# Layer 0's opening norm in eight pieces, later weight loads behind the tokens, and a last store in four parts

### What does this kernel compute?

```python
def rms_norm(x, g):
    xf = x.astype(jnp.float32)
    y = xf * lax.rsqrt(jnp.mean(xf * xf, axis=-1, keepdims=True) + EPS)
    return (y * g.astype(jnp.float32)).astype(x.dtype)

def pool_sgu_mixer(h, pool_buf, pos0, w_in, pool_maps, pool_scale, sgu_w, sgu_b, sgu_g, w_out):
    z = h @ w_in
    xa = z[..., :W_A]
    ga = z[..., W_A:2 * W_A]
    u = z[..., 2 * W_A:2 * W_A + W_B]
    v = z[..., 2 * W_A + W_B:2 * W_A + 2 * W_B]
    gb = z[..., 2 * W_A + 2 * W_B:]
    ...
    vn = rms_norm(v, sgu_g)
    yb = u * chunk_spatial_mix(vn, sgu_w, sgu_b) * jax.nn.silu(gb)
    out = jnp.concatenate([ya, yb], axis=-1) @ w_out

def reference(...):
    for i in range(DEPTH):
        hp = rms_norm(xp, norm_mix_g[i])
        ...
        xp = xp + op
        kp, vp = memory_kv(mem_prompt, norm_mem_g[i], w_k[i], w_v[i])
        xp = xp + cross_attend(rms_norm(xp, norm_xattn_g[i]), kp, vp, w_q[i], w_o[i])
    y_prompt = rms_norm(xp, norm_final_g)
```

### What was edited?

The first norm of layer 0 goes by eight pieces of x of 128, 128, 256, 256, 256, 512, 256 and 272 columns, loaded in this order. The first two are normed ahead of the v tiles, the squarings of the third too; tables place the squarings, sums and factors of the others between v tiles, and their scalings come in groups of four or eight chunks. Narrow pieces have four buffers for their squares. The weight units behind the first four are issued only when the last piece of x has landed. ScalarE does one small logarithm early. In layer 2 the scalings of the last block are split over v tiles 1 and 2. The last block of the result is stored in four parts, each as its chunks are scaled.

```diff
+FIRST = [(0, 128), (128, 128), (256, 256), (512, 256), (768, 256), (1024, 512), (1536, 256), (1792, 256 + NS)]
...
-        SQ = sb("SQ", [128, 2, 1024], BF16)
+        SQF = sb("SQF", [128, 2176], BF16)
...
-        FIRST = {1: (1, 0), 2: (1, 1), 4: (2, 0), 5: (2, 1), 7: (3, 0), 8: (3, 1), 10: (4, 0), 11: (4, 1),
-                 13: ("mem", 0), 14: ("mem", 1)}
+        def span(n, b):
+
+            if n == "mem":
+                return 0, 256
+            return FIRST[b] if n == 0 else BLK[b]
+
+        def piece(n, ti):
+            return [0, 1, 2, 2, 3, 3, 4, 4, 5, 5, 5, 5, 6, 6, 7, 7, 7][ti] if n == 0 else block_of(ti)
+
+        def pair_slots(n, b):
+            return 4 if span(n, b)[1] <= 272 else 2
+
+        def squares(n, b, p):
+            width = span(n, b)[1]
+            o = p % pair_slots(n, b) * (1024 if pair_slots(n, b) == 2 else 2 * width)
+            return SQF[:, o:o + 2 * width].rearrange("p (a c) -> p a c", a=2)
+
+
+
+        SUMS = {0: [(2, (0, 1, 2, 3))], 2: [(3, (0, 1, 2, 3))], 3: [(4, (0, 1, 2, 3))], 5: [(5, (0, 1))], 6: [(5, (2, 3))],
+                8: [(6, (0, 1, 2, 3))], 10: [(7, (0, 1, 2, 3))], 12: [("mem", (0, 1, 2, 3))]}
+        SQUARES = {1: (3, (0, 1, 2, 3)), 2: (4, (0, 1, 2, 3)), 4: (5, (0, 1)), 5: (5, (2, 3)), 7: (6, (0, 1, 2, 3)),
+                   9: (7, (0, 1, 2, 3)), 11: ("mem", (0, 1, 2, 3))}
+        SCALES = {0: 2, 2: 3, 3: 4, 6: 5, 8: 6, 10: 7, 12: "mem"}
+        CHUNKS = {0: (2, 0, 8), 2: (3, 0, 8), 3: (4, 0, 4), 4: (4, 4, 8), 6: (5, 0, 4), 7: (5, 4, 8), 8: (6, 0, 4), 9: (6, 4, 8),
+                  10: (7, 0, 4), 11: (7, 4, 8)}
...
-                q.wait_ge(*T.at("h", 2 * i, block_of(ti)))
+                q.wait_ge(*T.at("h", 2 * i, piece(2 * i, ti)))
...
                 if i == 0:
                     for p in range(4):
                         norm_pair(0, 0, p)
+                    for p in range(4):
+                        norm_pair(0, 1, p)
                 w = [weights() for _ in range(4)]
                 for ti in range(17):
                     v_proj(i, ti, w)
-                    if i == 0 and ti in FIRST:
-                        what, half = FIRST[ti]
-                        for p in (2 * half, 2 * half + 1):
+                    for what, pairs in SUMS.get(ti, []) if i == 0 else []:
+                        for p in pairs:
                             norm_pair("mem", 0, p) if what == "mem" else norm_pair(0, what, p)
...
             def square(n, b, p):
+                t0, width = span(n, b)
+                src = MEM[:, 2 * p:2 * p + 2, :] if n == "mem" else XP[:, 2 * p:2 * p + 2, t0:t0 + width]
                 if n == "mem":
-                    width, src = 256, MEM[:, 2 * p:2 * p + 2, :]
                     q.wait_ge(*T.at("mem loaded"))
+                elif n == 0:
+                    q.wait_ge(*T.at("x loaded", b))
                 else:
-                    width, src = BLK[b][1], XP[:, 2 * p:2 * p + 2, cols(b)]
-                    if n:
-                        tag, i = stage_before(n)
-                        q.wait_ge(*T.at("res", tag, i, 2 * p + 1, b))
-                    else:
-                        q.wait_ge(*T.at("x loaded", b))
-                if p % 2 in sq_free:
-                    q.wait_ge(*T.at(*sq_free[p % 2]))
-                act.activation(out=SQ[:, p % 2, 0:2 * width].rearrange("p (a c) -> p a c", a=2), in_=src, func=AF.Square).then_inc(
-                    *T.sig("act_done", "square", n, b, p))
-                sq_free[p % 2] = ("norm sum", n, b, p)
+                    tag, i = stage_before(n)
+                    q.wait_ge(*T.at("res", tag, i, 2 * p + 1, b))
+                ns = pair_slots(n, b)
+                if p >= ns:
+                    q.wait_ge(*T.at("norm sum", n, b, p - ns))
+                elif last_norm:
+                    pn, pb = last_norm[0]
+                    q.wait_ge(*T.at("norm sum", pn, pb, p + 2 if ns == 2 and pair_slots(pn, pb) == 2 else 3))
+                act.activation(out=squares(n, b, p), in_=src, func=AF.Square).then_inc(*T.sig("act_done", "square", n, b, p))
+                if p == 3:
+                    last_norm[:] = [(n, b)]
...
-                    for p in range(4):
-                        square(0, 0, p)
-                    norm_rs(0, 0)
-                    square(0, 1, 0)
-                    square(0, 1, 1)
+                    for b in range(3):
+                        for p in range(4):
+                            square(0, b, p)
+                        if b < 2:
+                            norm_rs(0, b)
...
                     if i and ti == 0:
                         norm_rs(2 * i, 4)
-                    if i == 0 and ti in FIRST:
-                        what, half = FIRST[ti]
-                        n, b = ("mem", 0) if what == "mem" else (0, what)
-                        if half == 0:
-                            square(n, b, 2)
-                            square(n, b, 3)
-                        else:
-                            norm_rs(n, b)
-                            if b in (1, 2, 3):
-                                square(0, b + 1, 0)
-                                square(0, b + 1, 1)
-                            elif b == 4:
-                                square("mem", 0, 0)
-                                square("mem", 0, 1)
+                    if i == 0 and ti in SCALES:
+                        norm_rs("mem", 0) if SCALES[ti] == "mem" else norm_rs(0, SCALES[ti])
+                    if i == 0 and ti in SQUARES:
+                        what, pairs = SQUARES[ti]
+                        for p in pairs:
+                            square("mem", 0, p) if what == "mem" else square(0, what, p)
...
+            act.activation(out=SN[:, 1:2], in_=EPSC[:], func=AF.Ln).then_inc(*T.sig("act_done", "table loaded"))
...
+                    h_all(0, 1)
                 for ti in range(17):
                     v_norm(i, ti)
-                    if i == 0 and ti in FIRST and FIRST[ti][1] and FIRST[ti][0] != "mem":
-                        h_all(0, FIRST[ti][0])
-                    if i and ti == 0:
-                        h_all(2 * i, 4)
+                    if i == 0 and ti in CHUNKS:
+                        b, c0, c1 = CHUNKS[ti]
+                        for kc in range(c0, c1):
+                            h_chunk(0, b, kc)
+                    if i and ti in (1, 2):
+                        for kc in range(4 * ti - 4, 4 * ti):
+                            h_chunk(2 * i, 4, kc)
                     if ti:
                         v_bias(i, ti - 1)
+                    if ti == 5:
+                        q.wait_ge(*T.at("sgu_w0 loaded", i))
+                        for g in range(4):
+                            dve.tensor_scalar(out=DG[:, g, :], in0=ident[0:16, 0:16], scalar1=WSC[:, g:g + 1], scalar2=None,
+                                              op0=ALU.mult).then_inc(*T.sig("dve_done", "sgu diag", i))
                 v_bias(i, 16)
...
+                if i == 0:
+                    q.wait_ge(*T.at("x loaded", 7))
                 load(MIXER_UNITS[i % 2] - 4)
...
             def x_load(b):
-                move("x_in%d" % b, ("x loaded", b), XP[:, :, cols(b)], x_d[:, :, cols(b)])
+                t0, width = FIRST[b]
+                move("x_in%d" % b, ("x loaded", b), XP[:, :, t0:t0 + width], x_d[:, :, t0:t0 + width])
 
             x_load(0)
             move("gains_in", ("gains loaded",), GV[:], gains_d)
+            x_load(1)
             even_loads(0)
-            for b in range(1, 5):
+            for b in range(2, 8):
                 x_load(b)
             move("mem_in", ("mem loaded",), MEM, mem_d)
...
-            for b in range(5):
+            for b in range(4):
                 q.wait_ge(*T.at("h", 2 * DEPTH, b))
                 move("y_out", ("y stored", b), y_d[:, :, cols(b)], XP[:, :, cols(b)])
+            for kc in range(0, 8, 2):
+                q.wait_ge(*T.at("h chunk", 2 * DEPTH, 4, kc + 1))
+                move("y_out", ("y stored", 4), y_d[:, kc:kc + 2, cols(4)], XP[:, kc:kc + 2, cols(4)])
```

More of the change, by code:

```diff
@@ L148, in build_program @@
         HD = sb("HD", [128, 2, 16], F32)
-        PS2 = sb("PS2", [128, 2, NS], F32)
         WSC = sb("WSC", [16, 4], F32)
@@ L152, in build_program @@
         PSA = st.enter_context(nc.psum_tensor("PSA", [128, 8, 512], F32))
+        SQ = SQF[:, 0:2048].rearrange("p (a c) -> p a c", a=2)
         EOb = EO[:].bitcast(BF16)
@@ L174, in build_program @@
         PT2 = SCR[:, 2640:3168]
-        POOLED = SQ[:].rearrange("p a (j c) -> p a j c", j=2)
+        PS2 = SCR[:, 3168:3200].rearrange("p (j s) -> p j s", j=2)
+        POOLED = SQ.rearrange("p a (j c) -> p a j c", j=2)
         CG = SCR[:, 0:1024].rearrange("p (a c) -> p a c", a=2)
@@ L187, in build_program @@
         MEM = PADS[:].bitcast(F32).rearrange("p (k m) -> p k m", k=8)
-        MNS = SQ[:].rearrange("p a c -> p (a c)").rearrange("p (k m) -> p k m", k=8)
```

(45 more changed lines are left out.)

### Where does the old version spend its time?

How to read it: one execution, slowest core, us unless ns; L and a number is a source line. 1 busy time by engine, 2 the same in 40 slices (tenths; PEclk the granted TensorE clock), 3 DMA queues, 4 the chain that set the end, 5 groups by cost and what they waited for, 6 DMA issues and landing times.

```text
span 3035.2 us, 48897 instructions; the slowest of 8 cores (3010.3 to 3035.2 us)
## 1 busy us (share of the span) xinstructions
PE 2803.3 (92%) x17584; PEld 1612.7 (53%) x17584; DVE 1638.7 (54%) x3147; ACT 982.5 (32%) x2065; POOL 189.1 (6%) x351
## 2 busy tenths in 40 slices
PE   3899998898999999998979999999889999999896
PEld 2655555544555555554456555554455555555543
DVE  2544586454656455564545347764546545556454
ACT  2411232453322022235523103245522312223452
POOL 0000001001000000000100000100100000000000
PEclk9899999998999999999989999999999999999998
DMA  9032344346312332283561213434632221326356
GB/s 223 3 71 54 50 79 77 64 81 114 56 29 36 49 50 49 50 105 66 98 132 36 43 32 74 84 63 85 109 65 46 39 49 39 67 49 79 69 108 159
DMA packets 79178, 214.71 MB, mean 71 GB/s; under 512 B 18944, under 2 KB 24192, under 8 KB 78752
## 3 DMA queue, kind: packets, MB, share of 16 engines
q0 software_dynamic: 48384, 173.04, 34.3%
q1 hardware_dynamic: 30560, 38.55, 4.9%
HBM read 364.95 MB, written 21.73 MB: 127 GB/s over the span
## 4 chain that ended last, share of the span: by engine, by line
PE 80%; DVE 7%; DMA 5%; ACT 4%; issue 3%; SPq 0%; DVEq 0%; POOL 0%; ACTq 0%; POOLq 0%
PE PSA L298 70%; PE PSA L364 2%; DMA WB<-w_in_c 2%; PE PSA L278 2%; PE PSA L488 2%; ACT YA L752 2%; DMA XP<-x 2%; DVE SCR L927 1%; DMA SCR<-cv 1%; DVE H L829 1%; PE PSA L467 1%; PE PSA L479 1%; ACT SQ L616 1%; DVE NM L1079 1%; PE PSA L504 1%
## 5 line engine op out<-in xcount | busy, mean ns | idle before, releaser
L298 PE MATMUL PSA<-H,WB 128*128 128x512 bf16 (+2 forms) x10240 | 1876.5, 343 | 29.8 <-DMA WB<-w_in_c 11.2
L298 PEld LDWEIGHTS PSA<-H,WB 128*128 128x128 bf16 x10240 | 1006.9, 99 | 843.7 <-issue 83.7
L298 PE MATMUL PSA<-YA,WB 128*128 128x512 bf16 (+2 forms) x2560 | 460.2, 338 | 1.9 <-DMA WB<-w_out_c 1.6
L840 DVE TENSOR_TENSOR XP<-PSA,XP 128x512 f32<-128x512 f32 (+2 forms) x480 | 277.2, 585 | 331.9 <-PE PSA L298 331.8
L601 ACT ACTIVATE SCR<-PSA 128x512 f32<-128x512 f32 (+5 forms) x320 | 164.7, 515 | 641.8 <-PE PSA L298 632.8
L298 PEld LDWEIGHTS PSA<-YA,WB 128*128 128x128 bf16 x2560 | 250.1, 98 | 200.7 <-issue 3.3
L601 ACT ACTIVATE YA<-PSA 128x512 bf16<-128x512 f32 (+2 forms) x400 | 202.9, 513 | 438.0 <-PE PSA L298 438.0
L616 ACT ACTIVATE SQ<-XP 128x1024 bf16<-128x1024 f32 (+2 forms) x180 | 158.1, 888 | 365.9 <-DVE XP L840 292.2
L1048 DVE SCALAR_TENSOR_TENSOR SCR<-SCR,GV 128x512 f32<-128x512 f32 (+1 forms) x320 | 205.9, 643 | 92.8 <-ACT SCR L601 75.5
L829 DVE SCALAR_TENSOR_TENSOR H<-XP,GV,RS 128x512 bf16<-128x512 f32 (+2 forms) x320 | 186.8, 641 | 68.1 <-ACT RS L631 68.1
L1027 DVE TENSOR_TENSOR SCR<-PSA,SCR 128x512 f32<-128x512 f32 (+2 forms) x160 | 94.0, 588 | 181.1 <-PE PSA L298 180.4
(11 more groups left out here) (98 smaller groups left out, 1510.2 us busy)
## 6 DMA issues: line engine op xcount, KB each, us to landing
SCR<-ck POOLq DMA_DIRECT2D x64, 512.0 KB, 5.9
SCR<-cv POOLq DMA_DIRECT2D x64, 512.0 KB, 7.5
WB<-w_in_c POOLq DMA_DIRECT2D x64, 512.0 KB, 9.4
WB<-w_in_ab POOLq DMA_DIRECT2D x40, 512.0 KB, 10.8
WB<-w_out_ab POOLq DMA_DIRECT2D x16, 512.0 KB, 7.5
WB<-w_k POOLq DMA_DIRECT2D x16, 512.0 KB, 6.8
WB<-w_v POOLq DMA_DIRECT2D x16, 512.0 KB, 10.1
WB<-w_q POOLq DMA_DIRECT2D x16, 512.0 KB, 14.2
```

The costliest lines, as they stand in the source:

```text
L298: mm = pe.matmul(PSA[:, k, 0:n], lhsT=wv[:, kc, c0:c0 + 128], rhs=src[:, kc], start=(kc == 0), stop=(kc == nk - 1))
L840: dve.tensor_tensor(out=XP[:, fc, cols(b)], in0=PSA[:, k, 0:BLK[b][1]], in1=XP[:, fc, cols(b)], op=ALU.add).then_inc(*T.sig("dve_done", "r ...
```

### How fast was the old version?

| | |
|---|---|
| time, median of 3 runs | 3037.43 us (3036.08 to 3040.46) |
| profiled execution: its time, and the span of its slowest core | 3036.78 us, 3035.2 us |
| spans of the eight cores | 3010.3 to 3035.2 us |
| TensorE matmul busy | 2803.3 us (92%) |
| VectorE busy | 1638.7 us (54%) |
| ScalarE busy | 982.5 us (32%) |
| chain that ended last | TensorE 80%, VectorE 7%, DMA 5%, ScalarE 4% |

### What was expected?

The prediction took the opening of layer 0, waiting for x, as the bound. Gains of 36 us in the v stage, 2.5 us at the end and 1 us in layer 2, summed as 39 us, gave 2,998 us, range 2,986 to 3,011.

### What happened to the run time?

Faster: a run takes 0.77% less time than it did.

The changed kernel takes 3018.72 us (median of 5 runs) against 3040.46 us for the kernel before; the ratio is 0.9923 with a 95% interval of 0.9904 to 0.9941, so 18 to 29 us are gained, 23 in the middle. One of the five runs of each kernel was in the chip's slower state (3204.99 and 3292.26 us); the medians count it, the ratio does not. The profiled execution took 3011.2 us, and its slowest core 3009.6 us where the one before took 3035.2 us: 25.6 us less.

What follows compares the result with a forecast made beforehand.

Steps and rivals of the forecast that it cites:

- the limit: Opening of layer 0: late arrival of x bounds the kernel there; the smaller first piece should land near 10 us.
- the start of tile 2: Layer 0's v stage: tile 2 waits for the scalings of the third piece of x and starts near 44 us.
- tail of 2.5 us: End of the kernel: storing the last block in four parts lets three overlap, a gain of 2.5 us.
- the start of tile 0: Layer 0's v stage: the first four weights set the start, estimated at 25 to 28 us.
- the pace from tile 2 on: Layer 0's v stage: 4.9 to 5.2 us for each of 15 tiles, 44 + 75 + 4 = 123 us.
- spreading the scalings: Layer 2: spreading the scalings of the last block gives about 1 us of gain.
- the whole gain reaches the end: Behind layer 0's v stage TensorE is the limit, so the 36 us gained there reach the end.
- The other side: Layer 0: late small pieces hold ScalarE, tiles pay 7 us at low clock; 3,041 us; chance of slower 0.02.

### Why the prediction named the right side and missed the size

The main cause of the gain is the opening of layer 0. Its v stage, the 17 v tiles, ends 29.1 us earlier on the mean of the eight cores (157.3 to 128.2 us), because the tokens come ahead of weights that nobody needs yet, and because the first norms are done in narrow pieces and mixed more finely with the v tiles. Put into the kernel before by itself, the wait that holds four weight units back until all tokens are in moved the last v projection from 152.3 to 140.3 us and the time by 15 us (ratio 0.9950, 0.9934 to 0.9966): ScalarE, which has to square the second block ahead of tile 0's statistics, got it at 43.59 us instead of 56.59 us. Taken out of the changed kernel, the same wait cost 8.9 us in the v stage. The other 17.1 us, from 140.3 to 123.2 us, are what is left when the hold is put in first: the narrower pieces, the finer norms and the new order of the work. Of these only two were undone alone: with the first 512 columns in one transfer the last projection started 1.5 us later, at 124.7 us, and with the scalings in groups of eight again 4.4 us later, at 127.6 us. How the rest divides was not tested.

**Right: the limit and the start of tile 2.** The prediction said that the arrival of x bounds the opening, that the first piece would land near 10 us, and that tile 2 would wait for the scalings of the third piece (tokens 256 to 511) and start near 44 us. Measured were 12.09 and 44.39 us, with a wait of 0.42 us for those scalings. The prediction gave the hold no part in this and only said that the held-back weights come in time; without the hold that piece reached ScalarE at 47.98 us instead of 35.76 us. Its tail of 2.5 us, from storing the last block in parts, measured 2.05 us on the slowest cores (8.86 to 6.81 us from the first of the last scalings to the end).

**Right by luck: the start of tile 0.** It was forecast at 25 to 28 us and came at 28.56 us, but the first four weights, which were to set it, did not: they had landed by 25 us. TensorE first sums the squares of the second piece, which came to ScalarE only at 26.85 us, and waited for them until 27.41 us.

**Wrong: the pace from tile 2 on.** The prediction took 75 us for 15 tiles and 4 us behind them, 79 us, so that the stage would end at 123 us (its gain of 36 us counts with 122); measured were 79.4 and 4.7 us, 84.0 us in all, to 128.43 us. One gap is worth more than the whole miss: the split puts the second half of the scalings of the 512-column piece one tile late, TensorE stands 5.96 us for it, and the tile behind the gap takes 6.02 us at a granted clock of 0.58 where a tile without a gap takes 3.66 us at 1.00. That is 8.3 us together. The Trainium skill (TensorE: Matmul & The Clock Gate, "What's actually happening") says that the low clock is the default and that activity releases it; these two tiles agree. The split as such was no mistake in layer 0: with the scalings in eights the wait for scalings shrank from 6.4 to 2.0 us, but the waits for biases grew from 5.0 to 13.4 us, and the last projection came 4.4 us later. A kernel with only this piece's scalings put together was not run, so what would be left of the gap is not shown.

**Wrong in sign: layer 2.** The prediction counted 1 us of gain from spreading the scalings there. It costs 1.4 us: with only that undone, layer 2's projections took 70.0 us instead of 71.5 us on all cores, and the time from layer 1's attention to layer 2's fell from 672.0 to 670.6 us. Eight scalings behind tile 0 fell into a time when VectorE had no bias to add; spread over tiles 1 and 2 they stand ahead of the first biases.

**Not borne out: that the whole gain reaches the end.** The prediction let the gain of layer 0 go through, since TensorE is the limit. The lead over the kernel before, in us at the start of each layer's attention and at the end, from one profile of each kernel:

| | layer 0 | layer 1 | layer 2 | layer 3 | end |
|---|---|---|---|---|---|
| mean of the eight cores | 28.8 | 26.6 | 23.8 | 22.2 | 25.3 |
| slower core of each pair, mean | 31.0 | 25.8 | 23.7 | 21.4 | 24.4 |
| faster core of each pair, mean | 26.6 | 27.4 | 23.9 | 23.1 | 26.1 |
| slowest core against slowest core | 29.3 | 29.4 | 28.0 | 24.2 | 25.6 |

A pair is two neighbours (0 and 1, 2 and 3, and so on), and its slower core is the one that comes later to layer 1's attention. In the kernel before, the cores of a pair enter layer 1 between 0.7 and 8.3 us apart and leave it 15.2 to 18.5 us apart; in the changed kernel they enter 0.1 to 2.5 us apart and leave 16.9 to 18.4 us apart. So the slower cores lose 5.2 us of their lead there. That size is not steady: in the six other kernels that were profiled the slower cores lost 0 to 4.6 us in layer 1 against the same profile of the kernel before, and the slowest core of the changed kernel lost nothing against the slowest one before. With layer 1's input weights loaded by half the lag stayed at 15.7 to 16.7 us, so why it arises is not settled. Part of what is lost in layer 2 is the split of the scalings; what is lost in layer 3 has no explanation here, and it is less than the cores of the kernel before differ among themselves there (789.9 to 800.9 us).

**The other side did not come.** The way to a slower kernel was that late small pieces would hold ScalarE and put every tile on the low clock. ScalarE did wait 27.0 us for pieces, but in three waits, the last ending at 35.76 us; from tile 2 on no piece was late.

The forecast was 2,998 us with a range to 3,011 us, and the median was 3018.72 us, 20.7 us more. Of these, 3 us are the start: the forecast counts from 3037.43 us, and the kernel before took 3040.46 us in the comparison. Between the two profiled slowest cores the gain was 25.6 us where the terms of the forecast add up to 39.5 us: 6.1 us are missing in the v stage (29.9 instead of 36 us), 2.4 us in layer 2, 3.8 us in layer 3 and 1.6 us elsewhere. The profiled execution, with 3011.2 us, was the quickest of the changed kernel; where the last 4 us, between its gain and that of the medians, lie was not traced.

### What carries over to other kernels?

At the start of a kernel, look at the order in which transfers are issued against the order in which they are needed: in the kernel before, four weight units were issued at 31.72 us and first used at 158.6 us, and holding them back brought 12.0 of the 29.1 us that the whole rewrite of the opening brought. Read the pace of a stage from the longest wait that the new order creates, not from an average tile, and place work on an engine where nobody behind it is waiting, which need not be where it is most evenly spread. When eight cores run the same program, follow a gain core by core and layer by layer: it can shrink on the way to the end, and the core that ends last is not the same one in each run.

### What did the runs show of the hardware that was not expected?

- The two cores of a pair come out of layer 1 with a lag that hardly depends on how they enter it: in 32 pairs of eight profiles they entered 0.1 to 8.3 us apart and reached layer 1's attention 15.2 to 19.1 us apart. In the changed kernel the slower core of one pair took 810.4 us for the layer and its partner 793.3 us, and its waits for weights there were 12.8 us against 1.1 us. In layer 3, entered with that lag, the same two took 795.2 and 794.0 us.
- The Trainium skill (HBM Reference, "Specifications (TRN2)") says that two cores share an HBM domain and its bandwidth. No run shows which cores share one. The pairs of the lag would fit, but half the bytes in layer 1's input units did not remove it, so no run here shows that bandwidth is the reason.
- The second piece of 512 KB was issued only 1.4 us after the first (2.47 and 1.05 us), with 108 KB of gains between them, but took 24.3 us to land where the first took 11.0 us. Four weight units of 512 KB, issued from 1.94 us on, and three loads for the mixing weights (256, 512 and 512 KB), issued from 3.46 us on, were under way meanwhile, and the core's 16 DMA engines were 96% busy between 8 and 28 us. Which of these loads delayed it was not tested.
